# Layer 0's projection: the products that turn the second modulation, spread over the chunks of one feature block

**Profiler page.** How to read it: one execution, slowest core, us unless ns; L and a number is a source line. 1 busy time by engine, 2 the same in 40 slices (tenths; PEclk the granted TensorE clock), 3 DMA queues, 4 the chain that set the end, 5 groups by cost and what they waited for, 6 DMA issues and landing times. The chain is left out here.

```text
span 1452.5 us, 24023 instructions
## 1 busy us (share of the span) xinstructions
PE 1370.8 (94%) x10212; PEld 1103.5 (76%) x10212; DVE 726.2 (50%) x1019; ACT 514.2 (35%) x784; POOL 161.8 (11%) x149
## 2 busy tenths in 40 slices
PE   5899999999899998988999999999969999999998
PEld 3788889878787887874555555558849999998785
DVE  5425114045254362448888888632218678652433
ACT  5222321234143242442222222233334466742422
POOL 1100000000000001103333333001220000121121
PEclk9899999999999999998999999989988999999999
DMA  9544622000010012318787878524321111113222
GB/s 322 196 160 145 193 90 54 1 19 19 30 37 30 1 37 87 128 26 320 293 306 294 305 291 319 203 103 131 116 82 55 57 45 30 30 30 135 88 101 73
DMA packets 102992, 180.87 MB, mean 125 GB/s; under 512 B 14789, under 2 KB 68939, under 8 KB 94698
## 3 DMA queue, kind: packets, MB, share of 16 engines
q1 hardware_dynamic: 88734, 95.44, 20.5%
q0 software_dynamic: 13824, 83.89, 15.1%
q10 hardware_dynamic: 332, 0.06, 0.0%
HBM read 162.10 MB, written 14.65 MB: 122 GB/s over the span
## 5 line engine op out<-in xcount | busy, mean ns | idle before, releaser
L79 PE MATMUL bank<-lru_x_hi,lru_w_hi 128*128 128x272 f32 x512 | 149.7, 292 | 1.3 <-DVE lru_x_lo L2060 1.3
L81 PE MATMUL bank<-lru_x_hi,lru_w_lo 128*128 128x272 f32 x512 | 149.4, 292 | 0.0
L80 PE MATMUL bank<-lru_x_lo,lru_w_hi 128*128 128x272 f32 x512 | 148.7, 290 | 0.0
L1375 PE MATMUL bank<-u_T,q_rows 32*64 32x512 f32 x2560 | 144.4, 600 | 0.0
L79 PE MATMUL bank<-in_x_hi,in_w_hi 128*128 128x364 f32 (+1 forms) x360 | 123.5, 343 | 5.5 <-DVE in_x_lo L569 5.5
L974 PE MATMUL bank<-u_T,arena 128*128 128x272 f32 (+1 forms) x512 | 117.9, 390 | 3.5 <-DVE q_lo L902 3.5
L80 PE MATMUL bank<-in_x_lo,in_w_hi 128*128 128x364 f32 (+1 forms) x360 | 120.4, 335 | 0.0
L81 PE MATMUL bank<-in_x_hi,in_w_lo 128*128 128x364 f32 (+1 forms) x360 | 120.2, 334 | 0.0
L1375 PEld LDWEIGHTS bank<-u_T,q_rows 32*64 32x64 f32 x2560 | 55.1, 135 | 77.9 <-issue 77.6
L974 PEld LDWEIGHTS bank<-u_T,arena 128*128 128x128 f32 x512 | 96.8, 190 | 22.6 <-issue 5.1
L1249 ACT ACTIVATE u_T<-bank 128x512 f32<-128x512 f32 x64 | 34.8, 595 | 188.9 <-PE bank L1385 188.9
(11 more groups left out here) (314 smaller groups left out, 2718.9 us busy)
## 6 DMA issues: line engine op xcount, KB each, us to landing
u_T<-in_w_ada SPq DMA_DIRECT2D x12, 2048.0 KB, 9.9
in_w_raw<-in_a_w_in SPq DMA_DIRECT2D x15, 512.0 KB, 15.1
lru_w_raw<-in_r_w_in SPq DMA_DIRECT2D x15, 512.0 KB, 4.2
x_tiles<-in_x_prompt SPq DMA_DIRECT2D x8, 512.0 KB, 12.2
g_mid<-u_T SPq DMA_DIRECT2D x4, 1024.0 KB, 5.0
u_T<-in_a_w_o SPq DMA_DIRECT2D x8, 512.0 KB, 7.9
u_T<-g_mid SPq DMA_DIRECT2D x8, 512.0 KB, 7.6
out_x_in<-in_x_prompt SPq DMA_DIRECT2D x8, 512.0 KB, 4.7
```

The source lines that it names most:

```text
L79: pe.matmul(out, w_hi, x_hi, start=start, stop=False)
L80: pe.matmul(out, w_hi, x_lo, start=False, stop=False)
L81: return pe.matmul(out, w_lo, x_hi, start=False, stop=stop)
L1375: mm = pe.matmul(bank[half, r, :], qr[rows, pr % 2, cb, half], keys, start=(cp == 0 and hb == 0), stop=(cp == CPS - 1 and hb == 1), tile_p ...
```

**Timings so far.**

- time, median of 3 runs: 1452.71 us (1449.51 to 1455.73)
- the profiled execution's own time, span: 1454.38 us, 1452.5 us
- TensorE (PE) busy: 1370.8 us, 94%
- VectorE (DVE) busy: 726.2 us, 50%
- ScalarE (ACT) busy: 514.2 us, 35%
- block 10 of the projection: from about 209 to 229 us of the span

**Computes.**

```python
def adaln(x, c, g, w, b):
    mod = c @ w + b
    shift, scale, gate = jnp.split(mod, 3, axis=-1)
    h = rmsnorm(x, g) * (1 + scale[:, None, :]) + shift[:, None, :]
    return h, gate[:, None, :]

def mla_project(h, pos, w_in, g_q, w_qb, g_kv, w_uk):
    B, T, _ = h.shape
    u = h @ w_in
    q_a, kv_a, k_pe, z = jnp.split(u, [Q_LORA, Q_LORA + KV_LORA, Q_LORA + KV_LORA + QK_ROPE], axis=-1)
    q = (rmsnorm(q_a, g_q) @ w_qb).reshape(B, T, N_HEADS, QK_NOPE + QK_ROPE)
...
def reference(...):
    for i in range(DEPTH):
        hp, gate_p = adaln(xp, c_prompt, norm_g[i], w_ada[i], b_ada[i])
        hs, gate_s = adaln(xs, c_sample, norm_g[i], w_ada[i], b_ada[i])
...
        if i % 2 == 0:
            ql_p, qp_p, ckv_p, kpe_p, z_p = mla_project(hp, pos_p, a_w_in[j], ...)
...
            ckv_past = cache_ckv[j, page_table].reshape(Bs, -1, KV_LORA)
...
        xp = xp + gate_p * out_p
        xs = xs + gate_s * out_s
```

**Change tried.** In block 10 the 16 products no longer stand together behind chunk 1. Three stand behind chunk 1, three each behind chunks 2, 3, 4 and 5, and the last one, with the transposition of the bias, behind chunk 6. The semaphore that VectorE waits for (`modt_done`) is raised by that transposition, as before.

```diff
-                def turn_modulation(r):
-                    pe.wait_ge(ada_out, NF)
-                    pe.wait_ge(bias_in, 16)
-                    for ch in range(16):
+                def turn_modulation(r, part):
+                    if part == 0:
+                        pe.wait_ge(ada_out, NF)
+                        pe.wait_ge(bias_in, 16)
+                    for ch in range(3 * part, min(3 * part + 3, 16)):
                         pe.matmul(region(r)[:, 0, 9 * ch:9 * ch + 9], mod_raw[:, ch // 4, P * (ch % 4):P * (ch % 4) + P],
                                   k["sel_sum"][:, 0:9], start=True, stop=True)
-                    pe.transpose(region(r)[:, 0, 144:160], bias_rows, k["ident"][0:16, 0:16]).then_inc(modt_done, 1)
+                    if part == 5:
+                        pe.transpose(region(r)[:, 0, 144:160], bias_rows, k["ident"][0:16, 0:16]).then_inc(modt_done, 1)
...
                     if i == 10:
-                        turn_modulation(r)
+                        turn_modulation(r, 0)
...
                     for kc in range(2, 5):
                         feature_block(i, kc)
+                        if i == 10:
+                            turn_modulation(r, kc - 1)
...
                     for kc in range(5, KC):
                         feature_block(i, kc)
+                        if i == 10 and kc < KC - 1:
+                            turn_modulation(r, kc - 1)
```

**Estimate beforehand.** TensorE was taken as the limit, with in-order VectorE next. The page-table product 5.5 us net later, the 3.3 us gain already counted, plus 2.1 us of low clock gave +7.6 us: 1460 us, range 1455 to 1465.

**Outcome.** The edit cost 0.58% of the run time.

The changed kernel takes 1461.47 us (median of 6 runs, 1460.5 to 1465.64); the kernel before, 1452.29 us beside it. The ratio is 1.0058 with a 95% interval of 1.0047 to 1.0069, so the change costs 8.4 us (6.8 to 10.0); the two medians themselves lie 9.2 us apart, inside that interval.

What follows compares the result with a forecast made beforehand.

Steps and rivals of the forecast that it cites:

- The lateness of the semaphore: Block 10: VectorE gets the turned modulation behind the seventh of eight chunks, at about 224.2 us instead of 217.3, 6.9 later.
- The stall: Block 11's page-table product (L717): starts at 238.6 us instead of 233.09, a stall of 9.9 us, 5.5 us net later.
- The clock behind the stall: Behind the page-table product's wait: idle TensorE loses its clock, and 4.3 us at 0.50 cost another 2.1 us.
- The gain in block 10: Small products between chunks keep the clock near 1.00, returning 1.2 and 2.15 us, together 3.3 us; block ends near 225.7.
- The sum: Whole kernel: 5.5 us net later plus 2.1 us at low clock, +7.6 us, with nothing behind taking it back.
- The other side: Page-table product: VectorE is in time, only the clock's 3.3 us remain, 1449.4 us; within 0.5% was given 0.40.

**Why the prediction was right, and what one of its terms missed.**

The prediction was 1460 us, 7.6 us slower, and the kernel takes 1461.47 us, 8.4 us (6.8 to 10.0) slower. The cause is the one it named: TensorE raises the semaphore for VectorE behind chunk 6 of block 10 instead of behind chunk 1, VectorE has 14.0 us of in-order work between its wait for the turned modulation (224.64) and the end of the next weight split (238.66), and TensorE stands still in block 11 until VectorE has then cast the page table: 9.55 us at that one product, where it waited 0.93 us before.

- **The lateness of the semaphore.** Predicted: VectorE gets the turned modulation at 224.2 us instead of 217.3. In the trace after it starts on it at 224.64, against 217.40 before, so 7.2 us later where 6.9 were forecast. Right.
- **The stall.** Predicted: 9.9 us at the page-table product, which starts at 238.6. Measured: 9.55 us, start at 238.88, against 0.93 us before. That the lateness alone does it was shown by moving only the transposition that raises the semaphore: with all 16 products still in one run the stall was 9.56 us and the kernel took 1464.24 us. That it is VectorE's queue was shown from the other end: with the 6.94 us reciprocal moved ahead of the wait the stall was 2.64 us and the kernel took 1455.21 us; with the whole normalisation behind the page-table work it was 0.92 us, and the kernel took 1452.72 us, as fast as the kernel before (1453.49 us beside it).
- **The clock behind the stall.** Predicted: 4.3 us at 0.50, costing 2.1 us. Measured: 3.9 us at 0.51; block 11 is 10.28 us longer, of which 8.62 are wait, so 1.7 us. The price was borrowed from the stretch behind the small products, where TensorE had been busy throughout and not idle, and that it came so near is partly luck: with the transposition alone moved 5.8 us ran at 0.50 behind the stall (2.7 us lost). The Trainium skill ("TensorE: Matmul & The Clock Gate", section "HAM oscillation — how this bites in real kernels") describes a kernel in which the products behind each wait for a transfer start at the lower clock, with waits of about 3 to 5 us. By that, the traces agree for the two stalls of 9.6 us. The wait of 2.64 us is shorter than those it speaks of, and 3.3 us ran at 0.50 behind it too; there the measurement decides.
- **The gain in block 10.** Predicted: 3.3 us, since the clock would no longer fall behind the run of small products. The pair of traces gives 3.11 us, and there the prediction looks exact. That is luck: it isn't a steady term, and the rows of 0.76 and 0.50 that it was read from were one execution. In four traces with the products in one run block 10 took 19.71, 18.18, 16.75 and 16.68 us, so 0.1 to 3.1 us above the 16.60 of the spread form and 1.2 us on average. In the time it doesn't show at all: without the stall the spread form took 1452.72 and 1452.75 us, the form in one run 1452.04 and 1452.19. Over all 22 executions of each form the means differ by 0.0 us, give or take 1.0, so a steady gain of 3.3 us is ruled out and one of up to 1 us isn't. What is left open is what decides in which executions the clock falls.
- **The sum.** With the average gain it is 10.28 - 1.2 = 9.1 us, inside the measured 6.8 to 10.0; with no gain it would be 10.3, a little outside, but the 10.28 is one trace as well. How large the gain is on average, between nothing and a microsecond or so, stays open. The predicted 7.6 us is the sum of the pair of traces (measured 7.3), in which the gain happened to be the largest of the four seen. So the mechanism and the size of the stall were right on their merits, and the last microsecond or two of the agreement is chance.
- **The other side.** The way to no loss that was named, VectorE being in time after all, didn't happen; its 1449.4 us wasn't reached either when the stall was taken away (1452.7), because the 3.3 us weren't there to be had in every execution.

**What to carry to other kernels.**

When work that ends in a semaphore is spread out, its last piece comes late. Find the engine that waits for it, add up what that engine has queued in program order up to the next thing that the bottleneck engine needs, and compare with the slack there: every microsecond beyond it is a stall, and the lower clock behind the stall comes on top (1.5 to 2.7 us here). A long operation that doesn't depend on the late value (here a reciprocal of 6.94 us, or the whole normalisation) can be queued elsewhere, and the loss goes. And a stretch of low clock in one trace is one execution; look at it in a second trace before it enters a sum.

**What the runs showed of the hardware.**

- The granted clock may or may not fall around the same run of small products. TensorE was never idle in that run of 16 products of 9 columns, each issued as two weight loads and two matmuls. It took 3.74 us with the clock at 1.00 in three of four traces. In the fourth the clock fell about 2.5 us into it, and the run took 4.74 us; in one of the three it fell about 1.2 us after it.
- Placing the 16 products in threes between the chunks costs nothing and hides next to nothing: at full clock block 10 took 16.60 us spread and 16.68 us with the products in one run.
- Short waits cost the clock at some times and not at others. Behind a wait of 2.64 us in mid-kernel 3.3 us ran at 0.50 in the one trace there is. Waits of 0.92 and 0.93 us at the same product left the clock at 1.00 in all five traces. A wait of 2.50 us at the start of the stage behind the projection left it at 1.00 in five of the eight traces of this case and cost 3 to 4 us at about 0.50 in the other three. So one trace doesn't tell what a wait of that length costs. This is that wait in the kernel before:

```profile
281.64 0.63 PE L982 MATMUL bank<-c_ident,arena 128*128 128x128 f32 x4 [2.50 <-PEq L2166]
```

- The reciprocal of 128 x 1088 values takes 6.94 us on VectorE, where one scaling of the same tile takes about 1.3 us (5.14 us for four): this one operation is half of the 14.0 us of queue that made the stall.
